# A decoder layer on eight cores: the first unit taken by feature tiles, branch weights used as plain float32, and dummy products in two waits of TensorE

## The chip, the cores and the metric

One Trainium2 chip, all eight cores. The program is launched once; every core computes 64 of the 512 output tokens, and nothing is exchanged between cores. The metric is the device time in microseconds of the slowest core, as a median over executions of the same program.

## The reference

x is 512 tokens of 1024 features. `rms_norm(x)` is multiplied by `w_in` (1024 x 8704). The columns give query, key and value of three groups of dilated attention, four inputs of a gated linear recurrence (query, forget gate, input, output gate), and two sets of gates. What matters here, cut to a few lines:

```python
h = rms_norm(x, pre_mix_norm)
proj = h @ w_in
merged = gates[0] * (y_attn @ w_branch_attn) + gates[1] * (y_hgrn @ w_branch_hgrn)
x = x + rms_norm(merged @ w_out, post_mix_norm)
h = rms_norm(x, pre_ffn_norm)
x = x + rms_norm(conv_ffn(h, w_up, conv_w, conv_b, w_down), post_ffn_norm)
```

`conv_ffn` multiplies by `w_up` (1024 x 5632), applies a causal convolution of width 3 and a gated GELU, and multiplies by `w_down` (2816 x 1024). All is float32.

## The kernel before

**Units.** All weights are streamed in units of 1 MB (128 partitions x 2048 float32). `UNITS` is the order, and n counts in it: F0, F1 (forget gate), I0, I1 (input), HQ0, HQ1, K and Q of the groups, V0, OG, then G0 to G7 (gates), V1 and V2 (four units in all), BH0, BH1 (`w_branch_hgrn`), BA0, BA1 (`w_branch_attn`), WO0, WO2, WO1, WO3 (`w_out`; even units multiply the first half of the merged features, odd ones the second half), then U0, U1, ... (`w_up`) and D0, ... (`w_down`). SyncE issues the loads in that order (`load`, L466); a load waits until the unit that held its slot before is done, some for an event more: U0 and U1 for the end of V2, U2 for the end of BH0, U5 (`AFTER_GATES`) for both halves of the merged features. All go through one queue of SyncE.

**Split products.** To keep float32 precision at the rate of the rounded type, a weight w is used as w_hi + w_lo: ScalarE writes w_hi (`high_part`, L547), VectorE w_lo = w - w_hi (`low_part`, L710), and TensorE makes three products (`three`, L1014 to L1016). The activations are split in the same way. Units for which `whole_weights` holds (V1, V2, odd U) are not split: they are used as plain float32 (L1156 for U).

**Order on the engines.** Each engine runs its own list in program order and walks over the units n = 0, 1, 2, ...; waits are semaphores. In each step, `split_ahead(n)` says up to which unit ScalarE (`high_until`) and VectorE (`low_until`) split by then. From unit G0 on, VectorE splits at the end of a step; ScalarE does so from unit `CLOSE` on and at its beginning before. In the step of BA0 or BA1 VectorE also reads that unit's product from PSUM and adds the other branch (L936, L937: `merged_ready`). After BA1, TensorE turns the first half of the merged features (`MERGED_AFTER`, L1190), after WO0 the second; ScalarE and VectorE split them (L652, L931), and WO0 and the others wait for that (`m_split`).

**The start.** x comes in four pieces of 512 KB (two feature slices k each, 4 KB per partition), F0 in two of 512 KB, F1 as one. For each of the eight slices k ScalarE writes `xw_hi` (L554) and VectorE `xw_lo` (L727). `past_unit` (TensorE) then takes F0 tile by tile: for j = 0 all eight slices, then for j = 1 all eight. The sum of squares of x for the norm is made by ScalarE (L560), VectorE (L731, L733) and GpSimd (L508, L509); `stats` (L1044) comes after F0, and after the first tile of F1 follow `broadcast_rstd` (L1055) and `bias_lines` (L1044, L1064). VectorE copies the broadcast (L752), and from there its chain of the forget gate goes on (L757 to L765, L839 to L843) until the decayed keys that TensorE transposes after I1 (`transpose_keys`, L1218).

**The second norm.** After WO3 the squares, the root (GpSimd, L498) and `h2` (L962) are made; TensorE turns `h2` (L1190) and starts U0.

**The end.** The last product D10 ends in two PSUM banks; ScalarE and VectorE copy one each (L688, L996), and TensorE adds their two row halves with a float32 matrix (`fold`, L1367). Squares, root and result follow.

Of the kernel before, what the change touches and what calls it, by code (L numbers as in the profile page):

```python
# [22 lines left out]
F32 = mybir.dt.float32  # L23
# [25 lines left out]
QT0 = SEQ - RES * QJ  # L49
# [14 lines left out]
UNITS += [("BH", i) for i in range(2)] + [("BA", i) for i in range(2)]  # L64
# [82 lines left out]
HI_AFTER_PAST, HI_AFTER_PV = 22, 39  # L147
# [3 lines left out]
def whole_weights(n):  # L151

    return UNITS[n][0] in VALUES or UNITS[n][0] == "U" and UNITS[n][1] % 2 == 1
# [28 lines left out]

def split_ahead(n):

    if n in (AT["WO", 2], AT["WO", 1]):
        return AT["U", 1]
# [16 lines left out]
    return [m for m in range(n + 1, N_UNITS) if not whole_weights(m)][ahead - 1]
# [16 lines left out]
DOWN_AFTER = {n + 2: u for n, u in UP_AFTER.items()}  # L220

# [15 lines left out]
def build(nc, A):  # L237
    ctx = ExitStack()
    with ctx:
# [68 lines left out]
        sum_four = place("sum_four", [P, 2, SEQ], F32, table_at + 6 * KB)  # L308
# [26 lines left out]
        h2_whole = place("h2_whole", [P, 4, QN])  # L335
# [7 lines left out]
        zero = place("zero", [P, 1])  # L343
        lb_a, lb_n, lb_b, hn05 = [place(n, [P, HH]) for n in ("lb_a", "lb_n", "lb_b", "hn05")]
# [6 lines left out]
        ya_hi, ya_lo = [place(n, [P, HH, RES * QJ], F32R) for n in ("ya_hi", "ya_lo")]  # L351
# [36 lines left out]
        def along(ap, t):  # L388
# [4 lines left out]
        x_landed = [sem(f"x_landed{i}") for i in range(4)]  # L393
        first_landed, first_hi = sem("first_landed"), sem("first_hi")
# [4 lines left out]
        x_hi_done, x_split, sq_done, four_ready, sum_ready, xq_hi, xq_ready = (  # L399
            sem("x_hi_done"), sem("x_split"), sem("sq_done"), sem("four_ready"), sem("sum_ready"), sem("xq_hi"), sem("xq_ready"))  # L400
# [5 lines left out]
        hi_done, first_lo, lo_done, unit_done = sem("hi_done"), sem("first_lo"), sem("lo_done"), sem("unit_done")  # L406
# [9 lines left out]
        near_turned, far_turned, pt_near, pt_far, ya_ready, ya_hi_done, ya_split = (  # L416
            sem("near_turned"), sem("far_turned"), sem("pt_near"), sem("pt_far"), sem("ya_ready"), sem("ya_hi_done"), sem("ya_split"))
# [33 lines left out]
        def _(sp):  # L451
# [17 lines left out]
            for i in range(4):  # L469
                ks = slice(2 * i, 2 * i + 2)  # L470
                sp.dma_start(x_raw[:, ks, :], A["xT"][:, ks, :]).then_inc(x_landed[i], 16)
                if i < 2:
                    cols = slice(1024 * i, 1024 * i + 1024)
                    sp.dma_start(raw[0][:, cols], A["stream"][0, :, cols]).then_inc((first_landed, landed[0])[i], 16)
            load(1)
# [16 lines left out]
        def _(pool):  # L492
            roots, steps = [0], [1]
# [8 lines left out]
            def run(ins):  # L502
                ins.then_inc(pool_step, 1)
                steps[0] += 1
                pool.wait_ge(pool_step, steps[0])

            pool.wait_ge(sq_done, 1)
            run(pool.tensor_tensor(sum_four[:, :, :], x_sq[:, 0:2, :], x_sq[:, 2:4, :], ALU.add))  # L508
            pool.tensor_tensor(sum_four[:, 0, :], sum_four[:, 0, :], sum_four[:, 1, :], ALU.add).then_inc(four_ready, 1)  # L509

# [23 lines left out]
        def _(act):  # L534
# [14 lines left out]
            act.dma_start(par[:, :], A["params"]).then_inc(par_landed, 16)  # L549
            act.wait_ge(par_landed, 16)  # L550
            for i in range(4):
                act.wait_ge(x_landed[i], 16)
                for k in (2 * i, 2 * i + 1):
                    tell(act.activation(xw_hi[:, k, :], x_raw[:, k, :], ACT.Copy, scale=p("pre")[:, k:k + 1]), x_hi_done)  # L554
                if i < 2:
                    cols = slice(1024 * i, 1024 * i + 1024)
                    act.wait_ge((first_landed, landed[0])[i], 16)
                    tell(act.activation(w_hi[0][:, cols], raw[0][:, cols], ACT.Copy), (first_hi, hi_done)[i])
            for ks in (slice(0, 4), slice(4, 8)):
                tell(act.activation(x_sq[:, ks, :], x_raw[:, ks, :], ACT.Square), sq_done)  # L560
            high_part(1)
# [28 lines left out]
            for n in range(N_UNITS):  # L590
# [55 lines left out]
                if n == AT["V2", 1]:  # L646
                    act.wait_ge(ya_ready, HH)
                    tell(act.activation(ya_hi[:, :, :], ya[:, :, :], ACT.Copy), ya_hi_done)
                if n in MERGED_AFTER:
                    half = MERGED_AFTER[n]  # L650
                    act.wait_ge(mt_done, half + 1)
                    tell(act.activation(act_hi[:, 4 * half:4 * half + 4, :], per_query(4 + half, 4), ACT.Copy, scale=0.5), m_hi)  # L652
# [5 lines left out]
                if n == AT["WO", 3]:  # L658
                    for half in range(2):
                        act.wait_ge(h2t_done, half + 1)  # L660
                        dst = h2_whole[:, :, :] if half else act_hi[:, 0:4, :]
                        tell(act.activation(dst, per_query(4 + half, 4), ACT.Copy), h2_hi)
# [33 lines left out]
        def _(dve):  # L696
# [21 lines left out]
            tell(dve.tensor_tensor(lb_a[:, :], p("lb0"), p("lb1"), ALU.subtract), lb_dif)  # L718
            for k in range(KC):
                if k == 2:  # L720
                    dve.wait_ge(first_hi, 1)
                    tell(dve.tensor_tensor(w_lo[0][:, 0:1024], raw[0][:, 0:1024], w_hi[0][:, 0:1024].bitcast(F32),  # L722
                                           ALU.subtract), first_lo)
                if k == 4:
                    low_part(0, slice(1024, 2048))
# [3 lines left out]

            dve.wait_ge(sq_done, 2)  # L730
            run(dve.tensor_reduce(x_sum[:, :], x_sq[:, 4:, :].rearrange("p k t -> p t k"), AX_X, ALU.add))  # L731
            dve.wait_ge(four_ready, 1)
            tell(dve.tensor_tensor(x_sum[:, :], x_sum[:, :], sum_four[:, 0, :], ALU.add), sum_ready)  # L733
            run(dve.memset(intra[:, :, :], 0.0))
            low_part(1)
# [68 lines left out]
            for n in range(N_UNITS):  # L804
# [107 lines left out]
                if n == AT["V2", 1]:  # L912
# [5 lines left out]
                    dve.wait_ge(ya_hi_done, 1)  # L918
                    tell(dve.tensor_tensor(ya_lo[:, :, :], ya[:, :, :], ya_hi[:, :, :].bitcast(F32), ALU.subtract), ya_split)
# [7 lines left out]
                if n in MERGED_AFTER:  # L927
                    half = MERGED_AFTER[n]
                    ks = slice(4 * half, 4 * half + 4)
                    dve.wait_ge(m_hi, half + 1)  # L930
                    tell(dve.scalar_tensor_tensor(act_lo[:, ks, :], per_query(4 + half, 4), 0.5, act_hi[:, ks, :].bitcast(F32),  # L931
                                                  ALU.mult, ALU.subtract), m_split)
# [10 lines left out]
                if name == "WO" and i % 2:  # L943
# [8 lines left out]
                    dve.wait_ge(m_split, 2)  # L952
# [40 lines left out]
                if n >= AT["G", 0] and n + 1 not in UP_AFTER and n != AT["BH", 0]:  # L993
# [16 lines left out]
        def _(pe):  # L1010
# [56 lines left out]

            def past_unit(n, name):
                if n:
                    split_weights(n)  # L1070
                for j in range(parts_of(n)):
# [8 lines left out]
                    else:  # L1080
                        first = NEAR0 if name == "K0" else 0
                        for k in range(KC):
                            if n == 0 and j == 0:
                                pe.wait_ge(x_split, k + 1)
                                pe.wait_ge(first_lo if k < KC // 2 else lo_done, 1)
                            ins = three(ps[:, bank, 0:SEQ - first],
                                        [(weights(n, KC, k, slice(P * j, P * j + P)), (xw_hi[:, k, first:], xw_lo[:, k, first:]))],
                                        first=k == 0, last=k == KC - 1)
                    ins.then_inc(unit_done, 1)
                    if (n, j) == (0, 1):  # L1090
                        stats()
                    if (n, j) == (1, 0):
# [42 lines left out]
            def query_unit(n, name, i):  # L1135
# [11 lines left out]
                elif name == "BA":  # L1147
                    pe.wait_ge(ya_split, 1)
                    hi, lo, cols = ya_hi, ya_lo, slice(RES - HALO, RES * QJ)
                elif name == "WO":  # L1150
                    pe.wait_ge(m_split, half + 1)
                elif name == "U" and half:

                    pe.wait_ge(h2_hi, 2)
                    for k in range(4):
                        ins = pe.matmul(ps[0:QN, bank_of(*FILLS[q]), :], h2_whole[:, k, :], raw[SLOT[n]][:, 512 * k:512 * k + 512],  # L1156
                                        start=False, stop=k == 3)
                    ins.then_inc(unit_done, 1)
                    return
                elif name == "U":  # L1160
# [149 lines left out]
            for n in range(N_UNITS):  # L1310
                name, i = UNITS[n]
                if name in PAST:
# [51 lines left out]

            for half in range(2):
# [106 lines left out]
```

## Time and profile before

| | us |
|---|---|
| median of the two runs | 395.84 (395.22 to 396.46) |
| the profiled execution | 396.56 |
| its span, slowest core (core 3) | 394.7 |
| spans of the eight cores | 384.2 to 394.7 |
| TensorE busy in the span | 352.8 |
| VectorE busy | 276.9 |
| ScalarE busy | 188.4 |

The span runs from the first to the last instruction of the slowest core; the execution's time is 1.9 us more. Times in rows are us from the span's start. "x2" in a row is a number of instructions, and a bracket at its end gives the idle time of the engine before it and what ended that time. Rows of TensorE come as matmul (PE) and weight load (PEld).

### The profile page before, as it was taken

What the parts mean: (1) busy time and instruction counts of PE and PEld (TensorE: products, weight loads), DVE (VectorE), ACT (ScalarE), POOL (GpSimd) and SP (SyncE); (2) the same over time, 40 slices, a digit from 0 to 9 for tenths busy, and PEclk for the clock granted to TensorE, in tenths of its full rate; (3) what the DMA queues carried; (4) which work ended last, traced back from release to release, by engine and by line L of the source; (5) the groups of instructions that cost most, each with busy time, mean ns of one, the idle gap of its engine ahead of it and who ended that gap; (6) DMA issues with size and microseconds to landing.
All of it is one profiled execution on the core that took longest, in us unless ns stands there. A gap on an engine that the chain in (4) does not pass through costs nothing.

```text
span 394.7 us, 5475 instructions; the slowest of 8 cores (384.2 to 394.7 us)
## 1 busy us (share of the span) xinstructions
PE 352.8 (89%) x2130; PEld 249.9 (63%) x2130; DVE 276.9 (70%) x351; ACT 188.4 (48%) x208; POOL 19.3 (5%) x31
## 2 busy tenths in 40 slices
PE   0688999999999999999979899997789999999972
PEld 0467799878868878888645599854445455445540
DVE  2664899475269427887889825577684999999973
ACT  2590324452051214444995644253435767657731
POOL 0031026000000000000000000200000000000000
PEclk9998699999999699999999989996989999999987
DMA  7982039562242399496986932599968999997000
GB/s 171 274 264 92 1 108 205 169 242 106 59 162 101 98 335 396 169 388 225 325 322 238 345 143 112 135 335 326 379 247 317 320 316 345 332 354 326 2 0 27
DMA packets 13305, 86.95 MB, mean 220 GB/s; under 512 B 1768, under 2 KB 1896, under 8 KB 3680
## 3 DMA queue, kind: packets, MB, share of 16 engines
q1 hardware_dynamic: 12080, 83.56, 61.0%
q0 software_dynamic: 1056, 2.95, 3.1%
q8 instruction: 17, 0.28, 0.3%
q10 hardware_dynamic: 144, 0.10, 0.1%
q14 instruction: 8, 0.07, 0.1%
HBM read 86.31 MB, written 0.28 MB: 219 GB/s over the span
## 4 chain that ended last, share of the span: by engine, by line
PE 69%; DVE 15%; ACT 7%; DMA 5%; issue 2%; SPq 1%; DVEq 0%; ACTq 0%
PE ps L1014 15%; PE ps L1015 15%; PE ps L1016 15%; PE ps L1156 9%; DVE w_lo L710 7%; PE ps L1112 4%; DMA x_raw<-in_xT 3%; ACT w_hi L547 3%; PE ps L1121 2%; DMA raw<-in_stream 2%; PE ps L1180 1%; PE ps L1182 1%; PE ps L1231 1%; ACT S L603 1%; DVE x_sum L731 1%
## 5 line engine op out<-in xcount | busy, mean ns | idle before, releaser
L710 DVE TENSOR_TENSOR w_lo<-raw,w_hi 128x2048 fp32r<-128x2048 f32 (+1 forms) x60 | 136.5, 2274 | 26.5 <-ACT w_hi L547 22.3
L547 ACT ACTIVATE w_hi<-raw 128x2048 fp32r<-128x2048 f32 x59 | 113.0, 1915 | 29.4 <-PE ps L1016 21.4
L1014 PE MATMUL ps<-xw_hi,w_hi 128*128 128x512 f32 (+1 forms) x128 | 51.2, 400 | 15.1 <-DVE w_lo L722 12.8
L1014 PE MATMUL ps<-w_hi,act_hi 128*66 128x512 f32 x132 | 55.9, 424 | 5.5 <-DVE w_lo L710 3.0
L1015 PE MATMUL ps<-w_lo,act_hi 128*66 128x512 f32 x132 | 53.4, 404 | 0.0
L1016 PE MATMUL ps<-w_hi,act_lo 128*66 128x512 f32 x132 | 53.0, 401 | 0.0
L1015 PE MATMUL ps<-xw_lo,w_hi 128*128 128x512 f32 (+1 forms) x128 | 49.6, 387 | 0.0
L1016 PE MATMUL ps<-xw_hi,w_lo 128*128 128x512 f32 (+1 forms) x128 | 49.3, 385 | 0.0
L1014 PEld LDWEIGHTS ps<-xw_hi,w_hi 128*128 128x128 f32 x128 | 26.3, 205 | 22.1 <-issue 13.5
L1156 PE MATMUL ps<-raw,h_whole 128*66 128x512 f32 x88 | 39.6, 592 | 0.0
L1014 PEld LDWEIGHTS ps<-w_hi,act_hi 128*66 128x66 f32 x132 | 18.6, 141 | 18.7 <-DVE w_lo L710 6.2
L1016 PEld LDWEIGHTS ps<-xw_hi,w_lo 128*128 128x128 f32 x128 | 26.3, 205 | 4.8
L1015 PEld LDWEIGHTS ps<-xw_lo,w_hi 128*128 128x128 f32 x128 | 26.4, 206 | 4.1
L1014 PE MATMUL ps<-w_hi,xw_hi 128*128 128x256 f32 (+1 forms) x96 | 27.2, 283 | 0.0
L1016 PE MATMUL ps<-w_hi,xw_lo 128*128 128x256 f32 (+1 forms) x96 | 27.1, 282 | 0.0
L1015 PE MATMUL ps<-w_lo,xw_hi 128*128 128x256 f32 (+1 forms) x96 | 27.1, 282 | 0.0
L1016 PEld LDWEIGHTS ps<-w_hi,act_lo 128*66 128x66 f32 x132 | 18.6, 141 | 13.2 <-issue 1.4
L1015 PEld LDWEIGHTS ps<-w_lo,act_hi 128*66 128x66 f32 x132 | 18.7, 142 | 12.1 <-issue 2.2
L1156 PEld LDWEIGHTS ps<-raw,h_whole 128*66 128x66 f32 x88 | 11.4, 139 | 19.4 <-issue 19.2
L1180 PE MATMUL ps<-w_lo,a_hl 128*64 128x512 f32 x44 | 20.2, 467 | 2.8 <-DVE a_hl L991 2.8
L819 DVE TENSOR_TENSOR K<-ps,rstd_b 128x512 f32<-128x512 f32 x8 | 8.5, 1065 | 16.3 <-PE ps L1016 16.2
L1112 PE MATMUL ps<-PT,x_tok 128*128 128x136 f32 x128 | 18.9, 297 | 0.0
(196 smaller groups left out, 456.2 us busy)
## 6 DMA issues: line engine op xcount, KB each, us to landing
raw<-in_stream SPq DMA_DIRECT2D x74, 1024.0 KB, 8.3
x_raw<-in_xT SPq DMA_DIRECT2D x4, 512.0 KB, 11.4
x_tok<-in_xt SPq DMA_DIRECT2D x1, 2048.0 KB, 15.4
raw<-in_stream SPq DMA_DIRECT2D x2, 512.0 KB, 10.7
table<-lines_scratch POOLq DMA_DIRECT2D x8, 128.0 KB, 5.6
table<-lines_scratch POOLq DMA_DIRECT2D x4, 194.0 KB, 4.4
con<-in_consts SPq DMA_DIRECT2D x1, 338.5 KB, 17.4
w_post<-in_post POOLq DMA_DIRECT2D x1, 264.0 KB, 9.0
```

The costliest lines, as they stand in the source:

```text
L547: tell(act.activation(w_hi[HI[n]][:, :], raw[SLOT[n]][:, :], ACT.Copy), hi_done)
L603: tell(act.activation(S[:, h, :], S[:, h, :], ACT.Exp, bias=low[:, h:h + 1], accum_out=L[:, h:h + 1]), exp_done)
L710: tell(dve.tensor_tensor(w_lo[SLOT[n]][:, cols], raw[SLOT[n]][:, cols], w_hi[HI[n]][:, cols].bitcast(F32), ALU.subtract), lo_done)
L731: run(dve.tensor_reduce(x_sum[:, :], x_sq[:, 4:, :].rearrange("p k t -> p t k"), AX_X, ALU.add))
L819: tell(dve.tensor_tensor(K12[int(name[1]) - 1][:, 2 * i + j, :, :], residues(ps[:, b, :]), residues(rstd_b[:, :]), ALU.mult), fill_read["d ...
L1014: pe.matmul(dst, w[0], m[0], start=first and i == 0, stop=False)
L1015: pe.matmul(dst, w[0], m[1], start=False, stop=False)
L1016: ins = pe.matmul(dst, w[1], m[0], start=False, stop=last and i == len(pairs) - 1)
L1112: ins = pe.matmul(z_half(m, r // 2)[:, r % 2, :, :], x_tok[:, r, P * tile:P * (tile + 1)], PT12[:, g, :, r, :], start=True, stop=True)
L1121: ins = pe.matmul(head_values(h), raw[SLOT[n]][:, at + HD * h:at + HD * (h + 1)], z[m % 2][:, h, :, :], start=m == 0 and h < 2, stop=False ...
L1156: ins = pe.matmul(ps[0:QN, bank_of(*FILLS[q]), :], h2_whole[:, k, :], raw[SLOT[n]][:, 512 * k:512 * k + 512], start=False, stop=k == 3)
L1180: ins = pe.matmul(ps[0:OWN, 6 + half, :], a[:, 0:OWN], lo, start=False, stop=False, skip_group_check=True)
```

## The change

- **Loads of the start.** x in eight pieces of 256 KB, F0 in four of 256 KB (2 KB per partition), mixed (x0, F0's first, x1, x2, F0's second, x3, ...); F1 in two of 512 KB. ScalarE and VectorE split F0 and F1 by these pieces (`high_piece`, `low_piece`).
- **First unit.** `first_unit` takes slice k for both tiles before slice k + 1. Ahead of it stand 8 dummy products of 512 columns, plain float32 (`WARM_START`). ScalarE has a small activation first, so that its table is loaded then. `stats` is moved to behind the second slice of F1's second tile, the broadcast and the bias lines to behind F1. The sum of squares is now made by ScalarE and VectorE without GpSimd, with other additions.
- **Plain float32.** BA0, BA1, WO1 and WO3 are not split: 4 float32 products in place of 12, from `ya` and from `late_whole`. The order is BH0, BA0, BH1, BA1; the first half of the merged features is turned after BH1. `split_ahead` has a table for this stretch, by which U0 is split in the step of BA0 and U2 in the step of BH1, at its end. Until now that was in the steps of WO0 and WO3.
- **Dummies.** `keep_warm(5, 7)` after WO3: 5 float32 products of 512 columns; `keep_warm(2, 2)` ahead of the fold: 2 such.

```diff
-UNITS += [("BH", i) for i in range(2)] + [("BA", i) for i in range(2)]
+UNITS += [(n, i) for i in range(2) for n in ("BH", "BA")]
...
-    return UNITS[n][0] in VALUES or UNITS[n][0] == "U" and UNITS[n][1] % 2 == 1
+    return UNITS[n][0] in VALUES + ("BA",) or UNITS[n][0] in ("WO", "U") and UNITS[n][1] % 2 == 1
...
+SPLIT_WITH = {AT["G", 6]: AT["BH", 0], AT["G", 7]: AT["BH", 1], AT["V1", 0]: AT["BH", 1], AT["V1", 1]: AT["WO", 0],
+              AT["V2", 0]: AT["WO", 0], AT["V2", 1]: AT["WO", 2], AT["BH", 0]: AT["WO", 2], AT["BA", 0]: AT["U", 0],
+              AT["BH", 1]: AT["U", 2], AT["BA", 1]: AT["U", 2], AT["WO", 0]: AT["U", 2], AT["WO", 2]: AT["U", 2],
+              AT["WO", 1]: AT["U", 2]}
...
-MERGED_AFTER = {AT["BA", 1]: 0, AT["WO", 0]: 1}
+MERGED_AFTER = {AT["BH", 1]: 0, AT["WO", 0]: 1}
-CLOSE = AT["BH", 1]
+CLOSE = AT["BH", 0]
...
+STATS_AFTER = (1, 1, 1)
+WARM_START = 8
+PIECES = [(0, slice(512 * i, 512 * i + 512)) for i in range(4)] + [(1, slice(1024 * i, 1024 * i + 1024)) for i in range(2)]
...
+            for k in range(KC):
+                sp.dma_start(x_raw[:, k, :], A["xT"][:, k, :]).then_inc(x_landed[k], 16)
+                if k % 2 == 0:
+                    load_piece(k // 2)
+            load_piece(4)
+            load_piece(5)
...
+            for k in range(KC):
+                act.wait_ge(x_landed[k], 16)
+                tell(act.activation(xw_hi[:, k, :], x_raw[:, k, :], ACT.Copy, scale=p("pre")[:, k:k + 1]), x_hi_done)
+                if k % 2 == 0:
+                    high_piece(k // 2)
+                if k == 5:
+                    tell(act.activation(x_sq[:, 0:4, :], x_raw[:, 0:4, :], ACT.Square), sq_done)
+            high_piece(4)
+            high_piece(5)
+            tell(act.activation(x_sq[:, 4:8, :], x_raw[:, 4:8, :], ACT.Square), sq_done)
...
+            low_piece(4)
+            dve.wait_ge(sq_done, 1)
+            run(dve.tensor_tensor(x_sq[:, 0:2, :], x_sq[:, 0:2, :], x_sq[:, 2:4, :], ALU.add))
+            low_piece(5)
             dve.wait_ge(sq_done, 2)
...
+            run(dve.tensor_tensor(x_sq[:, 4:6, :], x_sq[:, 4:6, :], x_sq[:, 6:8, :], ALU.add))
+            run(dve.tensor_tensor(x_sq[:, 0:2, :], x_sq[:, 0:2, :], x_sq[:, 4:6, :], ALU.add))
+            tell(dve.tensor_tensor(x_sum[:, :], x_sq[:, 0, :], x_sq[:, 1, :], ALU.add), sum_ready)
...
+            def keep_warm(count, bank):
+
+                for _ in range(count):
+                    pe.matmul(ps[:, bank, :], ones[:, :], con[:, 0:512], start=True, stop=True)
+
+            def first_unit():
+
+                pe.wait_ge(ones_ready, 1)
+                pe.wait_ge(q_zero, 3)
+                for _ in range(WARM_START):
+                    pe.matmul(ps[:, 7, :], ones[:, :], qpad[0][:, :, :, :].rearrange("p t r j -> p (t r j)"), start=True, stop=True)
+                for k in range(KC):
+                    pe.wait_ge(x_split, k + 1)
+                    if k % 2 == 0:
+                        pe.wait_ge(lo_done if k == 6 else piece_lo, 1 if k == 6 else k // 2 + 1)
+                    for j in range(2):
+                        ins = three(ps[:, bank_of(0, j), :],
+                                    [(weights(0, KC, k, slice(P * j, P * j + P)), (xw_hi[:, k, :], xw_lo[:, k, :]))],
+                                    first=k == 0, last=k == KC - 1)
...
+                elif whole_weights(n):
+                    if name == "BA":
+                        pe.wait_ge(ya_ready, HH)
+                        src, cols = ya, slice(RES - HALO, QR)
+                    else:
+                        pe.wait_ge(h2_hi if name == "U" else m_hi, 2)
+                        src = late_whole
...
+                elif name == "WO":
+                    pe.wait_ge(m_split, 1)
...
                 if n == AT["WO", 3]:
+                    keep_warm(5, 7)
...
+            keep_warm(2, 2)
             for half in range(2):
                 pe.wait_ge(both_ready[half], 1)
```

## Rows read from the trace of the kernel before

**Rows 1.** Spans and mean granted clock of two cores

```profile
core 3: 394.7 us, clock 0.951
core 7: 392.0 us, clock 0.956
```

**Rows 2.** Timeline of core 3 until I0: start, us, engine, line, operation

```profile
10.27 1.06 ACT L558 ACTIVATE w_hi<-raw 128x1024 fp32r<-128x1024 f32 x1
...
11.43 1.23 DVE L722 TENSOR_TENSOR w_lo<-raw,w_hi 128x1024 fp32r<-128x1024 f32 x1 [0.30 <-ACT w_hi L558]
...
12.80 0.77 PE L1014 MATMUL ps<-xw_hi,w_hi 128*128 128x512 f32 x1 [12.80 <-DVE w_lo L722]
...
19.20 1.48 ACT L554 ACTIVATE xw_hi<-x_raw,par 128x512 fp32r<-128x512 f32 x2 [0.83 <-DMA x_raw<-in_xT]
...
20.03 1.54 DVE L727 SCALAR_TENSOR_TENSOR xw_lo<-x_raw,par,xw_hi 128x512 fp32r<-128x512 f32 x2 [0.41 <-ACT xw_hi L554]
...
22.43 0.40 PE L1014 MATMUL ps<-xw_hi,w_hi 128*128 128x512 f32 x1
...
27.68 0.39 PE L1016 MATMUL ps<-xw_hi,w_lo 128*128 128x512 f32 x1
...
32.11 0.79 PE L1014 MATMUL ps<-xw_hi,w_hi 128*128 128x512 f32 x1 [1.49 <-DVE w_lo L710]
...
39.26 1.05 PE L1055 MATMUL ps<-diag,ones 128*128 128x128 f32 x8
...
44.39 0.80 PE L1014 MATMUL ps<-xw_hi,w_hi 128*128 128x512 f32 x1
...
49.21 0.39 PE L1016 MATMUL ps<-xw_hi,w_lo 128*128 128x512 f32 x1
```

**Rows 3.** Timeline of TensorE, core 3, from BH0 to U1

```profile
254.16 0.45 PE L1014 MATMUL ps<-w_hi,yh_hi 128*66 128x512 f32 x1
...
269.72 0.66 PE L1014 MATMUL ps<-w_hi,act_hi 128*66 128x512 f32 x1 [2.42 <-DVE act_lo L931]
...
286.15 0.46 PE L1190 MATMUL ps<-con,h 66*128 66x66 f32 x4 [2.80 <-DVE h L962]
...
288.21 0.66 PE L1014 MATMUL ps<-w_hi,act_hi 128*66 128x512 f32 x1
...
292.52 3.60 PE L1156 MATMUL ps<-raw,h_whole 128*66 128x512 f32 x8
```

**Rows 4.** Timeline of VectorE, core 3, in the same stretch

```profile
260.72 4.62 DVE L710 TENSOR_TENSOR w_lo<-raw,w_hi 128x2048 fp32r<-128x2048 f32 x2
265.37 0.68 DVE L936 SCALAR_TENSOR_TENSOR m_a<-gate,ps 66x512 f32<-66x512 f32 x1
```

**Rows 5.** Timeline of TensorE, core 3: the fold

```profile
385.59 2.09 PE L1367 MATMUL ps<-both,con 128*66 128x512 f32 x4
```

**Rows 6.** Four float32 products of an odd U unit, chain of waits

```profile
299.11 3.44 PE ps L1156 x8
```

**Rows 7.** Two windows of core 3: engines' busy time, granted clock, DMA share, GB/s

```profile
10.00:15.00 5.00, 2.20 (x5) 1.82 (x6) 3.82 (x5) 2.74 (x4) 0.00 (x0) 1.00 1.02 257
63.00:65.00 2.00, 2.00 (x19) 2.00 (x18) 1.83 (x6) 1.00 (x3) 2.00 (x4) 1.00 1.05 199
```

**Rows 8.** Timeline of VectorE and TensorE, core 3, at the end of I1

```profile
68.90 4.62 DVE L710 TENSOR_TENSOR w_lo<-raw,w_hi 128x2048 fp32r<-128x2048 f32 x2
...
75.21 0.60 PE L1218 MATMUL ps<-con,HK 128*128 128x128 f32 x4
75.56 0.48 PE L1014 MATMUL ps<-w_hi,act_hi 128*66 128x512 f32 x1
```

**Rows 9.** DMA issues of one unit each: U0 on core 3, U2 on cores 3 and 7

```profile
raw<-in_stream SPq DMA_DIRECT2D x1, 1024.0 KB, 5.4
...
raw<-in_stream SPq DMA_DIRECT2D x1, 1024.0 KB, 12.6
...
raw<-in_stream SPq DMA_DIRECT2D x1, 1024.0 KB, 16.6
```

More of the change, by code:

```diff
@@ L48 @@
 QJ = 17
-QT0 = SEQ - RES * QJ
+QR = RES * QJ
+QT0 = SEQ - QR
 NEAR = P + QN
@@ L392, in build @@
         landed = [sem(f"landed{i}") for i in range(N_SLOTS)]
-        x_landed = [sem(f"x_landed{i}") for i in range(4)]
-        first_landed, first_hi = sem("first_landed"), sem("first_hi")
+        x_landed = [sem(f"x_landed{k}") for k in range(KC)]
+        piece_landed = [sem(f"piece_landed{i}") for i in range(4)]
+        piece_hi, piece_lo = sem("piece_hi"), sem("piece_lo")
         par_landed, con_landed, xres_landed, rel_landed, norms_landed = (
@@ L466, in load, with load_piece @@
                 sp.dma_start(raw[s][:, :], A["stream"][n, :, :]).then_inc(landed[s], 16)
[L469 to L475, printed above, removed]
+            def load_piece(i):
+                n, cols = PIECES[i]
+                done_by = landed[SLOT[n]] if i == LAST_PIECE[n] else piece_landed[i - n]
+                sp.dma_start(raw[SLOT[n]][:, cols], A["stream"][n, :, cols]).then_inc(done_by, 16)
+            for k in range(KC):
[4 more added lines that the diff above has]
+            load_piece(5)
             sp.dma_start(con[:, :], A["consts"]).then_inc(con_landed, 16)
@@ L549, in _, with high_piece @@
             act.dma_start(par[:, :], A["params"]).then_inc(par_landed, 16)
+            act.wait_ge(ones_ready, 1)
+            run(act.activation(unused[:, :], ones[:, 0:1], ACT.Copy))
             act.wait_ge(par_landed, 16)
[L551 to L561, printed above, removed]
+            def high_piece(i):
+                n, cols = PIECES[i]
+                last = i == LAST_PIECE[n]
+                act.wait_ge(landed[SLOT[n]] if last else piece_landed[i - n], 16)
+                tell(act.activation(w_hi[HI[n]][:, cols], raw[SLOT[n]][:, cols], ACT.Copy), hi_done if last else piece_hi)
+            for k in range(KC):
[8 more added lines that the diff above has]
+            tell(act.activation(x_sq[:, 4:8, :], x_raw[:, 4:8, :], ACT.Square), sq_done)
             act.wait_ge(lb_dif, 1)
@@ L651, in _ @@
                     act.wait_ge(mt_done, half + 1)
-                    tell(act.activation(act_hi[:, 4 * half:4 * half + 4, :], per_query(4 + half, 4), ACT.Copy, scale=0.5), m_hi)
+                    dst = late_whole[:, :, :] if half else act_hi[:, 0:4, :]
+                    tell(act.activation(dst, per_query(4 + half, 4), ACT.Copy, scale=0.5), m_hi)
                 if name == "WO" and i % 2:
@@ L718, in _, with low_piece @@
             tell(dve.tensor_tensor(lb_a[:, :], p("lb0"), p("lb1"), ALU.subtract), lb_dif)
-            for k in range(KC):
[L720 to L725, printed above, removed]
+            def low_piece(i):
+                n, cols = PIECES[i]
+                last = i == LAST_PIECE[n]
+                dve.wait_ge(hi_done if last else piece_hi, n + 1 if last else i - n + 1)
+                tell(dve.tensor_tensor(w_lo[SLOT[n]][:, cols], raw[SLOT[n]][:, cols], w_hi[HI[n]][:, cols].bitcast(F32), ALU.subtract),
+                     lo_done if last else piece_lo)
+            for k in range(KC):
                 dve.wait_ge(x_hi_done, k + 1)
@@ L926, in _ @@
                          fill_read["dve"])
[L927 to L931, printed above, removed]
+                if n == AT["BH", 1]:
+                    dve.wait_ge(m_hi, 1)
+                    tell(dve.scalar_tensor_tensor(act_lo[:, 0:4, :], per_query(4, 4), 0.5, act_hi[:, 0:4, :].bitcast(F32),
                                                   ALU.mult, ALU.subtract), m_split)
@@ L992, in _ @@
                                            ALU.subtract), a_split)
-                if n >= AT["G", 0] and n + 1 not in UP_AFTER and n != AT["BH", 0]:
+                if n >= AT["G", 0] and n + 1 not in UP_AFTER:
                     low_until(split_ahead(n))
@@ L1146, in query_unit @@
                     hi, lo = yh_hi, yh_lo
[L1147 to L1154, printed above, removed]
+                elif whole_weights(n):
[5 more added lines that the diff above has]
+                        src = late_whole
                     for k in range(4):
-                        ins = pe.matmul(ps[0:QN, bank_of(*FILLS[q]), :], h2_whole[:, k, :], raw[SLOT[n]][:, 512 * k:512 * k + 512],
-                                        start=False, stop=k == 3)
+                        ins = pe.matmul(ps[0:QN, bank_of(*FILLS[q]), :], src[:, k, cols], raw[SLOT[n]][:, 512 * k:512 * k + 512],
+                                        start=name == "BA" and k == 0, stop=k == 3)
                     ins.then_inc(unit_done, 1)
                     return
+                elif name == "WO":
+                    pe.wait_ge(m_split, 1)
                 elif name == "U":
```

83 lines of the change are left out of this document (32 added, 51 removed).

## The prediction

> **What bounds the kernel now.** I read the spans by core first. They differ by 10 us; the slowest are those whose first transfers land late, and core 3 sets the time, with core 7 2.7 us behind [rows 1]. The page's busy times come next: TensorE works in 352.8 of 394.7 us, so what counts is where it idles or runs at the lower clock. The windows by stage show four such places that the change touches; the chain of waits names their causes.
>
> (a) The start. TensorE begins at 12.8, ends F0 at 27.9 and begins F1 at 32.1, after VectorE's sum of squares and its split of F1. The broadcast follows at 39.3, F1's second tile at 44.4 and I0 at 52.2 [rows 2]. (b) BH0 to U1: from 254.2 to 292.5, 38.4 us, with two waits of 2.4 and 2.8 us for VectorE [rows 3]. In it VectorE splits WO0 and WO2 (4.62 us) before it reads BA0's product, which was ready long since [rows 4]. (c) Between WO3 and U0, 5.2 us without dense work; U0 then starts at the lower clock. (d) The end: the fold starts at 385.6 at the full clock [rows 5].
>
> The clock is read from distances. From 44.39 to 48.8 the 512-column products start 0.43 us apart, from 49.21 on 0.23: 1.2 and then 2.4 GHz [rows 2]. After a lull the lower level thus lasted 4.7 us here; 3.2 us at 32.1. From 22.43 to 27.68 24 products start 0.228 us apart [rows 2]. A plain float32 product takes 3.44 / 4 = 0.86 us [rows 6].
>
> **The start, step by step (core 3).** The 8 dummies start at 3.1, when VectorE's memsets end. At half clock one takes 1.72 us; with 3.2 to 4.7 us at that level, all end between 11.7 and 12.5. The first slices are split by about 10, so they wait for the dummies; not for long, since the last slice decides. x7 is the last of the same 3 MB as before, so I let it land at 19.2 as now [rows 2]. ScalarE does x5's slice, a Square of 1.9 us, x6, F0's last piece and x7 in this order: x5 lands near 16.9, and 0.74 + 1.92 + 0.74 + 0.55 + 0.74 later it is 21.6. VectorE's 0.77 gives 22.4, and six products (1.37) end F0 at 23.8. TensorE needs 8 x 1.37 = 11 us from 12.4 on for all slices, which ends at 23.4: both limits agree.
>
> VectorE splits F1's first piece (1.23 us [rows 2]) until 24.0, and F1 starts. The second piece lands at 23.1 (F1 lands whole there now), is split by 26.4, and is needed at 26.7. After that VectorE adds 1.23 + 1.23 + 0.69: the sum is there at 29.6. F1's first tile takes 5.5 and two slices 1.4, so `stats` finds it at 30.9 with no wait. With 1.1 for `stats` and 4.1 for the rest, F1 ends at 36.15. Root and diagonal (some 2.7 us after `stats`) are ready by then. Broadcast and lines keep their 5.13 (39.26 to 44.39), so I0 starts at 41.3 and not at 52.2: 10.9 earlier. Of this 2.35 goes back: the lull before I0 is the one that F1's second tile had behind it, which no longer pays in F1 but in I0 (4.7 us at half speed), and F1's old share has been counted in its 7.8 us. So 8.55 remain at the end of I1: 66.7 where it was 75.2 [rows 8].
>
> There a second chain ends. VectorE's forget chain starts with the broadcast, only 39.26 - 36.15 = 3.1 earlier. Its end, the split of HQ0, moves from 71.2 to 68.1, while TensorE would want it at 67.0. HQ0 therefore starts at 68.1 where it was 75.56: **7.5 us gained**. HQ1's split ends at 70.4, before HQ0 and the transposes do. The stages from there to V2 are released by TensorE's own progress (SyncE's waits are for finished units) and move as a whole. Removing the GpSimd additions costs nothing: they ran beside F0. The early table load (1.28 us) is hidden by the dummies.
>
> A rule speaks against the small pieces. In the window 10 to 15 the engines of DMA are full (share 1.02) at 257 GB/s with 4 KB rows; where the table's rows of 512 and 776 bytes move, they are as full at 199 [rows 7]. 2 KB rows lie between; I take them as the 4 KB ones, the nearer in kind, and keep 3.7 us as the other end (3 MB at 257 against 199: 12.2 and 15.8). By the Trainium skill, "DMA: Bandwidth & Descriptors", Bandwidth, transfers should be batched to 1 MB or more; its table has 0.95 us for 64 KB and 6.15 us for 1 MB. An estimate along the line between them gives twelve pieces of 256 KB 23.9 us and six of 512 KB 20.3, so the sum would be 3.6 us worse. No run here has shown it.
>
> **V2.** The split in V2's first step goes, another comes at its end. By the distances of the reads at the four borders it was worth 0.3 us: **0.3 gained**.
>
> **BH0 to U1.** Offsets are from BH0's start (254.16 now). Twelve products take 2.75, four float32 ones 3.44. So each of the four units costs 0.7 more on TensorE and saves 1.92 on ScalarE and 2.3 on VectorE. TensorE: BH0 to 2.8, BA0 to 6.2, BH1 to 9.0, turn 0.3, BA1 to 12.7, WO0 to 15.4. The first half's split is ready at 11.4. Were nothing late, WO2, WO1 and WO3 would end at 25.5, against 28.9 now.
>
> But the change puts the split of U2 into the step of BH1, at its end, in front of VectorE's read of BA1. U2 is loaded only when BH0 is done, behind U0 and U1 and beside the four norm vectors. It is issued at 257.18 and lands 12.6 us later, offset 15.6; U0 took 5.4 [rows 9]. Nothing in the change hastens this. ScalarE has w_hi at 17.55, VectorE w_lo at 19.9, and its two operations on BA1 (0.68 + 0.69) give the second merged half at 21.35. TensorE, done with WO0 at 15.4, waits 5.9 us to turn it. Behind VectorE's wait stands BA1's read, behind ScalarE's the copy of the turned half, and SyncE's load of U5 waits for the merged half too (not urgent: U5 is used 33 us later). WO2 then runs as WO0 did now after its lull (269.72 to 274.67, 4.95): to 26.7. WO1 and WO3: 33.6.
>
> The 5 dummies take 4.3 more, to 37.9. The root chain needs 4.2 us in this time and is covered; the two turns, the copy and the split (1.3) lead to U0 at 39.2. The clock stays up, so U0 takes 2.75 and U1 starts at 41.9, against 38.36 now [rows 3]: **3.5 lost**. Without dummies U0 would start 0.7 earlier and pay 1.7 for the clock; they gain 1.0, counted in this. From U1 on the up and down stage keeps its 8.3 us for a pair of units, filled by TensorE.
>
> **The fold.** The 2 dummies (1.7 us) stand in front of the fold, at the full clock already. They delay the first half by 1.7, the second by 1.5, since that one waited for its copy: **1.5 lost**. Where the clock is down there, bounds are 3.4 lost and 0.5 gained (fold at 0.86 and not 1.7 a half).
>
> **Sum.** -7.5 - 0.3 + 3.5 + 1.5 = -2.8: core 3 ends at 391.9. On core 7 U2 lands 16.6 us after its issue [rows 9], 4.0 later, and its stretch is now 0.3 longer, so it loses 7.2 there: 392.0 - 7.8 + 7.2 + 1.5 = 392.9. The slowest core ends at 392.9, the execution at 394.8, 1.8 less than the profiled 396.6; applied to the median 395.84: **394.0 us**.
>
> **Rivals.** *No wait for U2* (it lands by offset 9.7, or the wait has cover that I do not see): the sum for core 3 is -7.5 - 0.3 - 4.5 + 1.5 = -10.8, the execution 385.0. For it: VectorE and ScalarE lose 9 and 8 us of work here. Against it: U2's landing and a fixed program order. Chance 0.17.
>
> *Slices land later*: rows of 2 KB at 199 GB/s. x7 lands 3.7 later, F0 and all that follows too; the sum becomes -2.8 + 3.7, and the time 397.7. It is slower than before once the last slice lands 1.8 us later than now, at 21.0. By the skill's page named above it would be 3.6, the same to 0.1. Against it: the queue is full throughout, so that pieces overlap. Chance 0.2.
>
> *The start's gain is swallowed* (G0 to V1 is ruled by VectorE and transfers; if those do not move with TensorE, 3 to 4 us of the 7.5 go): 397.5. Against it: the windows 75 to 170 show TensorE without a gap, and loads wait for it. Chance 0.08.
>
> **How the numbers follow.** The forecast's chance is 0.55, its own range 390.5 to 397. With the rivals the range is 385.5 to 398.5. 2% (7.9 us, about what a measurement of this kernel can tell from no change) is passed only by the first rival and a mild form of it: faster 0.17. Slower by over 2% needs two misfortunes at once: 0.03.
>
> **What would show it.** Right: F0 ends near 24, I0 starts near 41 at half speed; HQ0 waits about 1 us for its split. VectorE's split of U2 stands directly in front of BA1's read, and TensorE idles 5 to 9 us between WO0 and the turn. U0 starts at the full clock. The second fold ends 1.5 us later after D10. Wrong: no gap after WO0 (then about 385), or x7's slice landing past 21 on the slow cores.

## The result and the profile after

The changed kernel takes 402.12 us (median of 11 runs), the kernel before 397.41 beside it (10 runs): a ratio of 1.0124, 95% interval 1.0075 to 1.0173. It is slower by 1.2%, and 8.1 us above the 394.0 predicted, outside the range of 385.5 to 398.5; a small gain was forecast, a small loss came. (Five of the eleven executions of the change ran in a second, slower state of the chip, in which some cores show a lower granted clock; the ratio leaves such executions out, and the other six lie at 401.1 to 402.1 us.) The profiled execution took 401.44 us. Its spans, core by core:

```profile
core 0: 395.8 us, clock 0.957
core 1: 399.6 us, clock 0.962
...
core 3: 399.5 us, clock 0.966
...
core 7: 394.6 us, clock 0.962
```

Core 3 went from 394.7 to 399.5 [rows 1]. I take it stage by stage from the first products of each stage on TensorE: HQ0, V1, BH0, U1 and the fold.

| core 3, us | before | after | difference | predicted |
|---|---|---|---|---|
| HQ0 starts | 75.56 | 68.22 | -7.34 | -7.5 |
| HQ0 to V1 | 146.70 | 145.70 | -1.00 | 0 |
| V1 to BH0 | 31.90 | 35.82 | +3.92 | -0.3 |
| BH0 to U1 | 38.36 | 46.05 | +7.69 | +3.5 |
| U1 to the fold | 93.07 | 94.89 | +1.82 | +1.5 |
| fold to the end | 9.11 | 8.82 | -0.29 | 0 |

The sum is +4.8. The two halves of the miss are the third row and the fourth, 4.2 us each above the forecast. The start first, core 3's TensorE and VectorE, answering to [rows 2, 8]:

```profile
3.25 9.11 PE L1081 MATMUL ps<-qpad,ones 128*128 128x512 f32 x16 [3.25 <-DVE qpad L718]
11.80 0.79 PE L1017 MATMUL ps<-xw_hi,w_hi 128*128 128x512 f32 x1
...
20.65 0.75 DVE L730 SCALAR_TENSOR_TENSOR xw_lo<-x_raw,par,xw_hi 128x512 fp32r<-128x512 f32 x1
...
24.12 0.50 PE L1017 MATMUL ps<-xw_hi,w_hi 128*128 128x512 f32 x1 [0.39 <-DVE w_lo L725]
...
31.08 1.07 PE L1047 MATMUL ps<-ones,x_sum 128*128 128x2 f32 x10
...
41.28 0.41 PE L1017 MATMUL ps<-w_hi,xw_hi 128*128 128x256 f32 x1 [0.84 <-DVE HF L821]
...
65.88 4.62 DVE L712 TENSOR_TENSOR w_lo<-raw,w_hi 128x2048 fp32r<-128x2048 f32 x2
...
68.22 0.44 PE L1017 MATMUL ps<-w_hi,act_hi 128*66 128x512 f32 x1 [1.67 <-DVE w_lo L712]
```

The dummies end at 11.8. The last slice is split at 21.4, a microsecond before the forecast, F1 begins at 24.1, the sums of squares are taken at 31.1, I0 starts at 41.3 (its 256-column products 0.21 us apart, which is the lower level, 1.2 GHz), and HQ0 waits 1.67 us for its split. The starts of F1, the sums, I0 and HQ0 lie within 0.2 us of the forecast; the wait before HQ0 was to be 1.1 us.

In V1, ScalarE (first two rows), VectorE (next two) and TensorE (last two) of core 3:

```profile
216.81 1.91 ACT L544 ACTIVATE w_hi<-raw 128x2048 fp32r<-128x2048 f32 x1 [4.94 <-DMA raw<-in_stream]
219.47 1.03 ACT L613 ACTIVATE z<-ps,par 128x272 f32<-128x272 f32 x2
...
218.82 2.29 DVE L712 TENSOR_TENSOR w_lo<-raw,w_hi 128x2048 fp32r<-128x2048 f32 x1 [4.09 <-ACT w_hi L544]
221.15 1.04 DVE L917 TENSOR_SCALAR z<-ps,par 128x272 f32<-128x272 f32 x2
...
213.92 2.02 PE L1138 MATMUL ps<-PT,x_tok 128*128 128x136 f32 x16
221.79 1.17 PE L1147 MATMUL ps<-z,raw 128*64 128x68 f32 x16 [5.85 <-DVE z L917]
```

V1 starts at 213.92, but BH1, the unit that ScalarE and VectorE have to split first, lands only at 216.5, and its split begins at 216.81. Both engines stand before that split, with V1's own reads (L613, L917) behind it in their queues, and TensorE stands still for 5.85 us. In the kernel before, V1 began at 222.26. ScalarE waited there for a load too, but for that of BH0 and 5 us earlier; BH1, next in line, had landed at 219.7, and ScalarE took it up at 220.36 without a wait. Its ScalarE, VectorE and TensorE:

```profile
217.24 1.92 ACT L547 ACTIVATE w_hi<-raw 128x2048 fp32r<-128x2048 f32 x1 [3.58 <-DMA raw<-in_stream]
...
220.36 1.92 ACT L547 ACTIVATE w_hi<-raw 128x2048 fp32r<-128x2048 f32 x1
...
220.90 4.62 DVE L710 TENSOR_TENSOR w_lo<-raw,w_hi 128x2048 fp32r<-128x2048 f32 x2
225.55 1.04 DVE L910 TENSOR_SCALAR z<-ps,par 128x272 f32<-128x272 f32 x2
...
226.20 0.82 PE L1121 MATMUL ps<-z,raw 128*64 128x68 f32 x16 [1.93 <-DVE z L910]
```

Even there V1's reads waited behind two splits of 2.3 us, and TensorE waited 1.93 us for them; I had taken this for the stage's natural length. 5.85 less 1.93 is the +3.92 of the table.

The landing of BH1 against V1's start can be read on every core. With the order of before (this kernel and the run *new start alone* below, sixteen cores) its load is issued 8.3 to 8.4 us ahead of V1 and lands 0.4 to 3.7 us ahead of it. In the change it is issued 5.3 to 5.4 us ahead, one unit later, takes 7.2 to 7.9 us (4.7 to 7.9 before) and lands 1.8 to 2.6 us behind V1's start, on all eight cores. Core 3, before and after:

```profile
raw<-in_stream SPq DMA_DIRECT2D x1, 1024.0 KB, 5.7
...
raw<-in_stream SPq DMA_DIRECT2D x1, 1024.0 KB, 7.9
```

From BH0 to U1, core 3, the rows that answer to [rows 3, 4]: VectorE's split of U2 and its read of BA1, then TensorE:

```profile
270.73 2.29 DVE L712 TENSOR_TENSOR w_lo<-raw,w_hi 128x2048 fp32r<-128x2048 f32 x1 [8.30 <-ACT w_hi L544]
273.06 0.69 DVE L939 SCALAR_TENSOR_TENSOR m_a<-gate,ps 66x512 f32<-66x512 f32 x1
...
265.15 0.39 PE L1019 MATMUL ps<-w_hi,act_lo 128*66 128x512 f32 x1
274.52 0.70 PE L1217 MATMUL ps<-con,m_a 66*128 66x66 f32 x4 [8.98 <-DVE m_a L940]
...
287.12 4.46 PE L1074 MATMUL ps<-con,ones 128*128 128x512 f32 x10
291.41 0.66 PE L1217 MATMUL ps<-con,h 66*128 66x66 f32 x8
```

This is the wait that was forecast, at the place forecast, but of 8.98 us and not 5.9. The load's row, which answers to [rows 9], says why:

```profile
raw<-in_stream SPq DMA_DIRECT2D x1, 1024.0 KB, 15.9
```

U2 landed 15.9 us after its issue, and I had reckoned with the 12.6 that core 3 had before. The landing time does not belong to a core: core 7, with 16.6 before, has 12.3 here, and the eight cores had 12.6 to 16.6 before and have 12.3 to 16.1 now. The chain of waits of core 1, the slowest, holds both stalls, each as a transfer, ScalarE's half of the split and VectorE's:

```profile
209.17 7.62 DMA raw<-in_stream
217.14 1.92 ACT w_hi L544
219.15 2.30 DVE w_lo L712
221.48 0.51 DVE z L917
...
252.92 16.11 DMA raw<-in_stream
269.10 1.92 ACT w_hi L544
271.11 2.30 DVE w_lo L712
273.44 0.69 DVE m_a L939
274.16 0.70 DVE m_a L940
274.90 0.70 PE ps L1217 x4
```

Last the fold, answering to [rows 5]: its first half stands behind the two dummies.

```profile
388.96 1.88 PE L1074 MATMUL ps<-con,ones 128*128 128x512 f32 x4
390.68 1.88 PE L1399 MATMUL ps<-both,con 128*66 128x512 f32 x4
```

### The profile page after: what moved, and what is told of

It is laid out like the page before. It is cut to its first block, busy times and chain, and to the rows that moved or that the text cites. A ratio compares the mean times of both kernels' runs of the same rounds, so it can differ in the third digit from the quotient of the medians.

```text
span 399.6 us, 5502 instructions; the slowest of 8 cores (394.6 to 399.6 us)
## 1 busy us (share of the span) xinstructions
PE 360.7 (90%) x2144; PEld 250.4 (63%) x2144; DVE 267.2 (67%) x350; ACT 181.2 (45%) x207; POOL 15.8 (4%) x29
## 4 chain that ended last, share of the span: by engine, by line
PE 63%; DVE 17%; DMA 9%; ACT 6%; SPq 2%; issue 2%; DVEq 0%; ACTq 0%
PE ps L1017 12%; PE ps L1018 12%; PE ps L1019 12%; PE ps L1181 10%; DMA raw<-in_stream 9%; DVE w_lo L712 6%; PE ps L1138 4%; ACT w_hi L544 3%; PE ps L1147 3%; PE ps L1074 2%; PE ps L1207 1%; PE ps L1209 1%; PE ps L1258 1%; PE ps L1217 1%; SPq L477 1%
## 5 line engine op out<-in xcount | busy, mean ns | idle before, releaser
L712 DVE TENSOR_TENSOR w_lo<-raw,w_hi 128x2048 fp32r<-128x2048 f32 x54 | 123.8, 2292 | 31.5 <-ACT w_hi L544 30.1
L544 ACT ACTIVATE w_hi<-raw 128x2048 fp32r<-128x2048 f32 x54 | 103.4, 1916 | 52.8 <-DMA raw<-in_stream 30.4
L1017 PE MATMUL ps<-w_hi,act_hi 128*66 128x512 f32 x124 | 52.0, 420 | 6.1 <-DVE w_lo L712 4.6
L1018 PE MATMUL ps<-w_lo,act_hi 128*66 128x512 f32 x124 | 49.7, 401 | 0.0
L1019 PE MATMUL ps<-w_hi,act_lo 128*66 128x512 f32 x124 | 49.4, 399 | 0.0
L1017 PE MATMUL ps<-xw_hi,w_hi 128*128 128x512 f32 (+1 forms) x128 | 48.3, 377 | 0.5 <-DVE w_lo L725 0.5
L1018 PE MATMUL ps<-xw_lo,w_hi 128*128 128x512 f32 (+1 forms) x128 | 47.1, 368 | 0.0
L1181 PE MATMUL ps<-raw,late_whole 128*66 128x512 f32 x104 | 46.6, 592 | 0.0
L1181 PEld LDWEIGHTS ps<-raw,late_whole 128*66 128x66 f32 x104 | 13.7, 139 | 23.8 <-issue 23.5
L917 DVE TENSOR_SCALAR z<-ps,par 128x272 f32<-128x272 f32 x16 | 8.0, 501 | 17.3 <-PE ps L1138 17.2
L826 DVE TENSOR_TENSOR K<-ps,rstd_b 128x512 f32<-128x512 f32 x8 | 8.5, 1065 | 16.4 <-PE ps L1019 16.4
## 6 DMA issues: line engine op xcount, KB each, us to landing
raw<-in_stream SPq DMA_DIRECT2D x2, 512.0 KB, 12.3
```

Source lines behind the costliest of these rows:

```text
L544: tell(act.activation(w_hi[HI[n]][:, :], raw[SLOT[n]][:, :], ACT.Copy), hi_done)
L712: tell(dve.tensor_tensor(w_lo[SLOT[n]][:, cols], raw[SLOT[n]][:, cols], w_hi[HI[n]][:, cols].bitcast(F32), ALU.subtract), lo_done)
L826: tell(dve.tensor_tensor(K12[int(name[1]) - 1][:, 2 * i + j, :, :], residues(ps[:, b, :]), residues(rstd_b[:, :]), ALU.mult), fill_read["d ...
L917: tell(dve.tensor_scalar(z[m % 2][:, :, 2:4, :].rearrange("p h r j -> p r h j"), z_half(m, 1), p("pre")[:, 4 * half + k:4 * half + k + 1], ...
L1017: pe.matmul(dst, w[0], m[0], start=first and i == 0, stop=False)
L1018: pe.matmul(dst, w[0], m[1], start=False, stop=False)
```

## The experiments

The theory after the result: two splits stand, in VectorE's and ScalarE's fixed order, ahead of work that is ready, and each waits for a load; the parts of the change are themselves gains. The rivals: the new order or the plain float32 products cost the time; the start brings the eight cores into step and so makes loads late. The ratios are to the kernel before, timed beside each (its medians 394.8 to 396.2 us, and 397.41 beside the change); the distances are core 3's. Most runs have four or five executions, the change eleven, the first two experiments ten each. Where runs are compared with the change, I take the difference of the ratios, times 396 us.

| run | us | ratio (95%) | V1 to BH0 | BH0 to U1 |
|---|---|---|---|---|
| before | | 1 | 31.9 | 38.4 |
| the change | 402.12 | 1.0124 (1.0075 to 1.0173) | 35.8 | 46.1 |
| U2's split late | 393.62 | 0.9919 (0.9881 to 0.9957) | 35.6 | 34.1 |
| BH1's split late | 395.38 | 0.9998 (0.9958 to 1.0038) | 28.3 | 46.5 |
| both late | 385.27 | 0.9723 (0.9645 to 0.9801) | 28.3 | 34.0 |
| both late, no fold dummies | 383.34 | 0.9666 (0.9596 to 0.9737) | 28.3 | 34.3 |
| the same, no start dummies | 382.81 | 0.9655 (0.9585 to 0.9725) | 28.3 | 34.1 |
| the same with them, no norm dummies | 385.76 | 0.9748 (0.9697 to 0.9800) | 28.3 | 35.1 |
| new start alone | 390.02 | 0.9867 (0.9803 to 0.9931) | 30.0 | 37.5 |
| late stage alone, both splits late | 386.55 | 0.9772 (0.9719 to 0.9825) | 29.2 | 34.0 |
| late stage alone, splits as in the change | 405.19 | 1.0241 (1.0166 to 1.0317) | 34.9 | 43.1 |

**U2's split behind WO3.** Five entries of the table of splits:

```diff
-              AT["BH", 1]: AT["U", 2], AT["BA", 1]: AT["U", 2], AT["WO", 0]: AT["U", 2], AT["WO", 2]: AT["U", 2],
-              AT["WO", 1]: AT["U", 2]}
+              AT["BH", 1]: AT["U", 0], AT["BA", 1]: AT["U", 0], AT["WO", 0]: AT["U", 0], AT["WO", 2]: AT["U", 0],
+              AT["WO", 1]: AT["U", 0]}
```

> The changed kernel with U2 split in the step of WO3, as the kernel before does, and no longer in the step of BH1. Theory (the wait for U2's landing decides between WO0 and WO2): the idle time of 8 to 10 us in front of the turn of the second merged half goes, and with it the 2 us of half clock in WO2; against them some 1 us of VectorE's split comes back after WO3. BH0 to U1 takes 36 to 38 us and not 46; the kernel is 7 to 9 us faster than the changed one, 393 to 395 against 402. Rival (TensorE would wait there in any case, for the transfers of the norm vectors or of U0): BH0 to U1 stays above 43 us and the time above 399.

The wait is gone, as the theory has it, and the stage takes 34.1 us, 12 less and 2 less than expected. (The prediction's first rival had 33.9 for the stage without the wait.) The execution gains 8.1 of them. V1 to BH0 stays at 35.6, and the slowest core is now core 0, which takes 96.7 us from U1 to the fold (core 3: 94.9; the last section shows what such a difference can be).

**BH1's split in the step of V1's second unit.**

```diff
-SPLIT_WITH = {..., AT["G", 7]: AT["BH", 1], AT["V1", 0]: AT["BH", 1], AT["V1", 1]: AT["WO", 0],
+SPLIT_WITH = {..., AT["G", 7]: AT["BH", 0], AT["V1", 0]: AT["BH", 0], AT["V1", 1]: AT["BH", 1],
```

> The changed kernel with BH1 split in the second step of V1 and not in the step of G7. BH1 now stands behind BA0 in the order of loads, so its slot is the one that comes free after G5 and not after G4; in the changed kernel's trace ScalarE waits 4.9 us for it and VectorE's first reads of V1 stand behind. Theory of the order: that wait goes, the first weighed tokens of V1 to BH0 take 32 us and not 36, and the kernel is 3 to 4 us faster, about 398.5. Rival theory of bandwidth (the eight cores now reach this stage within 2.5 us of each other, where they were 11 us apart, and transfers take longer whatever is split when): the stretch stays at 35 us or more, since other splits wait instead, and the gain is under 1 us.

It gained 5.0 us by the ratios (6.7 by the medians), where 3 to 4 were expected: the distance falls by 7.5 to 28.3, 3.6 below the kernel before and below the 32 expected. Of the rival, by which the stretch stays at 35 us or more, nothing is seen. VectorE's reads in V1 now follow TensorE directly, the first two of them here:

```profile
216.13 0.50 DVE L917 TENSOR_SCALAR z<-ps,par 128x272 f32<-128x272 f32 x1
217.01 0.50 DVE L917 TENSOR_SCALAR z<-ps,par 128x272 f32<-128x272 f32 x1 [0.38 <-PE ps L1138]
```

The wait for U2 stays, and grows by a microsecond, as BH0 starts earlier and the load does not land so much earlier:

```profile
268.81 0.70 PE L1217 MATMUL ps<-con,m_a 66*128 66x66 f32 x4 [10.01 <-DVE m_a L940]
```

**Both.** The two edits together.

> Both splits late. If the two waits are independent, the gains add: 10 to 13 us faster than the changed kernel, 389 to 392, that is 5 to 8 us faster than the kernel before. If the first wait only hides the second (the transfers are behind anyway), the gain is that of the U2 run alone, 393 to 395.

385.27 us, 4 us less than the lower end of the expectation. By the ratios it is 15.9 us faster than the change, where the two single gains make 13.1; with intervals of 1.5 to 3 us on each ratio the gains may simply add. Both distances of core 3 are those of the single runs. Eight cores end within 379.3 and 381.6 us.

**Both, without the dummies ahead of the fold.**

```diff
-                    keep_warm(2, 2)
```

> Both splits late and without the two dummy products ahead of the fold. Theory of the prediction: they delay the end by 1.5 us, so this run is 1.5 us faster than the run with both splits late. Rival: they keep the clock up for the fold, and without them it is up to 0.5 us slower.

383.34 us, 1.9 less, though the intervals overlap. TensorE is at the full clock at the fold without them on seven of the eight cores (0.71 granted on core 1, the exception), so they only stand in front of the fold.

**The new start alone**, on the late stage of before.

> The kernel before with the new first unit only: piecewise loads and feature-tile order, dummy products and early activation table; the late stage, its order and its splits are those of before. Theory (the start is worth what it moves on the slowest cores, and the rest of my loss came from the late stage): kt0 of cores 1 and 3 at 65 to 66 us where before had 73.84 and 75.21, the cores' spans within about 3 us of one another, some 2 us given back before V1, so 388 to 390 us, ratio about 0.98. Rival (the gain is swallowed on the way, since eight cores in step with one another contend for the same loads): V1 no earlier than 219 us on cores 1 and 3, 394 to 397 us, ratio about 1.0.

The theory holds: the product of `HK` at the end of I1 [rows 8] (kt0 above) begins at 66.7 and 64.2 us on cores 1 and 3 (73.8 and 75.2 before), V1 at 215.0 and 213.2, and the time is 390.0. The spans lie 6 us apart, though, not 3, and the gain is 5.5 us. Core 2, which had reached that product at 66.0 before, gains 0.7 there.

**The late stage alone**, with both splits late and no fold dummies, on before's start.

> The kernel before with its own start, and with the late stage of the change at its best: units in the order BH0, BA0, BH1, BA1, WO0, WO2, plain float32 for BA and for the odd WO units, the five dummy products ahead of U0, none ahead of the fold, and both disputed splits late (BH1's in the step of V1's second unit, U2's behind WO3). Theory (the late stage by itself is a gain once no load stands ahead of a split): V1 to BH0 28.3 us and BH0 to U1 34 us on core 3, where before had 31.9 and 38.4, so about 8 us less, 387 to 389 us, ratio about 0.98. Rival (the plain float32 products and the order gain nothing, and what the fast version has comes from the start): BH0 to U1 37 to 39 us, 394 to 397 us.

386.55 us, ratio 0.9772: order, plain float32 and the dummies ahead of U0, with both splits late, are together no loss but the larger gain; what each has in it was not separated. 0.9867 times 0.9772 is 0.9642, against 0.9666 measured for both parts.

**The late stage alone with the change's own table of splits.**

> The changed kernel's late stage with the change's own two early splits (BH1's in the step of G7, U2's ahead of U0), on the start of the kernel before; no dummy products ahead of the fold. It tells whether the two stalls belong to the late stage itself or need the new start, which brings all eight cores into step. Theory (they belong to it: each split stands ahead of VectorE's next work, whatever the start did): V1 to BH0 at 35 to 36 us and BH0 to U1 at 44 to 46 us on core 3, so 10 to 12 us more than with both splits late, 397 to 400 us. Rival (U2 lands 16 us after its issue only because the cores are in step; with the old start, cores 0, 2, 5 and 6 some us ahead, it lands after 12 to 13 us as the kernel before's row had it): BH0 to U1 at 41 to 42 us, 393 to 395 us.

405.19 us, more than either expected. Between this kernel and the one above only table entries differ, and they cost 18.6 us. The expectation's own stages add up to that: 35 to 36 and 44 to 46 us, against 28.3 and 34, are 17 to 20 us more, and not the 10 to 12 that it drew from them. Both stalls are there without the new start:

```profile
227.57 1.18 PE L1116 MATMUL ps<-z,raw 128*64 128x68 f32 x16 [4.62 <-DVE z L904]
...
277.65 0.70 PE L1186 MATMUL ps<-con,m_a 66*128 66x66 f32 x4 [6.18 <-DVE m_a L927]
```

Core 3's U2 took 12.9 us to land here, and its 43.1 us from BH0 to U1 lie between theory and rival; on other cores the load took up to 16.0. BH0 to U1 takes 40.9 to 46.3 us over the eight cores here, and 42.7 to 46.1 in the change: the cores need not be in step for U2 to land late. The start differs by execution too: the product of `HK` begins at 69 to 74 us in this one, at 68 to 72 in the one above.

One core of this run tells the two parts of the first stall apart. On core 2 the load of BH1 took only 4.9 us and landed 0.5 us ahead of V1's start; with the same order and the same table V1 to BH0 took 32.3 us there, against 34.8 to 35.8 on the seven others, where BH1 landed 0.9 to 2.7 us behind it.

**No dummies at the start.** `WARM_START` 0.

> The fastest version so far (both splits late, no dummy products ahead of the fold) without the eight dummy products at the start. Theory (the first unit's end is set by the last slice of its input and by the work behind it, so the dummies are worth nothing): kt0 within 0.5 us of 66 us, time within 0.7 us of the version with them (ratio between the two 0.998 to 1.002). Rival (the dummies lift the clock for the first unit): first unit's products and the statistics slower by 1.5 us or more, 385 us and over.

382.81 against 383.34 us, ratios 0.9655 and 0.9666: no difference. On core 3 F0 begins at 9.4 at the lower clock (512-column products 0.43 us apart) and ends at 24.1, where it ended at 23.7 in the change.

**No dummies ahead of U0.**

```diff
-                    keep_warm(5, 7)
```

> The fastest version so far without the five dummy products between the second norm's sums and U0. Theory (they hold the granted clock at 1.0 for U0's 16 products): without them U0 runs at the half clock, its start is up to 0.7 us earlier and its end 1 us later, so 384 to 385 us. Rival (VectorE, not TensorE's clock, sets U1's start): U1 starts at the same time as with them, no difference beyond 0.3 us.

2.4 us slower than the version with them (in ratio 0.8%, intervals overlapping), more than the 1 us expected. Of it 0.7 us (core 3) to 1.7 (core 4) is in BH0 to U1. The rest is not in this stage; the last section has it.

## Why the prediction was wrong

**The start** was right on core 3 in mechanism and sum: F0's end, the clock at I0, a wait before HQ0, -7.34 for -7.5. Only the split of the last slice came a microsecond earlier than forecast. *Slices land later* did not happen on the slow cores (1, 3, 4 and 7): x7 is split at 19.1 to 21.4, before at 20.2 to 21.6. What I did not see is that the cores which had been early would gain less: the product of `HK` begins at 64.2 to 66.7 us on the eight cores, where it was 66.0 to 75.2. Cores 0, 2, 5 and 6 had been 4 to 9 us ahead of core 3, and behind such a lead their own later waits did not count; now no core has one.

**HQ0 to BH0: the step that failed.** I wrote that the stages to V2 "are released by TensorE's own progress ... and move as a whole" and gave V2's splits 0.3 us. But the order BH0, BA0, BH1 also puts BH1's load one place later, while its split stayed in the step of G7. That is a wait for a transfer ahead of V1's reads, +3.9 us on core 3. I worked out this very mechanism for U2 and did not ask it of the other units whose place moved. *BH1's split late* removes it and more. That it is the later load that makes the split late rests on the rows: early on the sixteen cores with the old order, late on the eight of the change, and late on seven of eight with the new order on the old start, the eighth having no such stall. No run moved the load alone, and how much of the lateness is its place (3 us) and how much its longer transfer (some 1 to 2 us) is read from these rows, not tested.

**BH0 to U1: right mechanism, wrong size.** The split of U2 stands before BA1's read and TensorE idles between WO0 and the turn, as written. The term was 3.5 and measured 7.7. 3.3 of the missing 4.2 is U2's landing (15.9 us for 12.6). The prediction had core 7's 16.6 in its hand, and with it a stretch of 38.7 + 7.2 = 45.9 us there, but gave core 3 its own row of one execution. Of the remaining 0.9 us 0.7 lie behind the turn, from there to U1. With 7.2 in place of 3.5 and the V1 term, the sum for core 3 would have been -7.5 + 3.9 + 7.2 + 1.5 = +5.1, against +4.8.

**No wait for U2** was priced at 385.0 with U2's wait alone taken away; the run that took it away gave 393.6, as BH1's stall remained. With both away, it is 385.3; that this meets the 385.0 is in part luck, as the price had no term for V1 to BH0, which fell 3.6 us below the kernel before.

**The dummies.** At the fold, 1.5 predicted; in the table above 1.8 more before it and 0.3 less behind it, 1.5 in all, and 1.9 between the two runs. Ahead of U0, a gain of 1.0 predicted, 0.7 to 1.7 seen in the stage. At the start no difference was seen without them.

**The start's gain is swallowed**: not so alone (390.0); some 2 of the 7 us do not reach the end.

**The rule on small transfers** (the Trainium skill, "DMA: Bandwidth & Descriptors", Bandwidth) would, by the prediction's estimate from its table, have made the last slice 3.6 us later. The slow cores do not show such a price: their last slice lands at 17.0 to 19.7 us, before at 17.7 to 19.1. On cores 0, 2, 5 and 6 it lands at 16.7 to 18.8 us where it was 13.1 to 15.1, and is split at 19.0 to 21.7 where it was 16.4 to 18.1; that may be the smaller pieces or all eight cores loading at the same pace. No run tells these apart.

## What to carry to other kernels

When units change places, write down for each one when its load can be issued (which unit frees its buffer), when it lands, and what stands behind its split in each engine's queue; a split that waits for a load belongs behind the reads that are ready, not ahead of them. Here that one table was worth 16 us and hid two gains of 5 and 9. Take a transfer's time as the worst of all cores' rows, not as that of the one core that sets the end: which core has the long transfer changes (U2 on core 7: 16.6 us before, 12.3 after).

## What the runs showed that was not expected

The granted clock drops, on some cores, in the last 20 us, where TensorE waits for VectorE between down units (2.43 and 1.72 us without the drop). Core 0, about the same part of the program, without the norm dummies and without the start dummies; the granted clock is the number behind the busy times of the five engines, and 0.66 is a stretch partly at 1.2 and partly at 2.4 GHz:

```profile
366.00:376.00 10.00, 8.24 (x20) 4.34 (x20) 4.48 (x7) 2.56 (x7) 0.00 (x0) 0.66 0.00 0
```

```profile
360.00:370.00 10.00, 6.00 (x20) 2.80 (x20) 5.03 (x9) 2.62 (x7) 0.54 (x1) 1.00 0.00 0
```

It makes U1 to the fold 94.8 us instead of 93.2. In the kernel without norm dummies this holds for six of eight cores, in the one without start dummies for none, in the one with both of these for one. With the norm dummies in place it also holds for two of eight in *late stage alone, both splits late* and for four of eight in *U2's split late* (96.8 us for 94.9 there), so they do not prevent it. It is worth 1.6 us where it strikes the slowest core, which is about the surplus of that run over its expectation. Whether the dummies ahead of U0 have a part in it stays open; nothing in these runs ties a lull 90 us earlier to it.
